# RMSNorm statistics taken tile by tile inside the residual projection, and the norm's scale moved from ScalarE to VectorE

**Trace summary.** How to read it: one execution, slowest core, us unless ns; L and a number is a source line. 1 busy time by engine, 2 the same in 40 slices (tenths; PEclk the granted TensorE clock), 3 DMA queues, 4 the chain that set the end, 5 groups by cost and what they waited for, 6 DMA issues and landing times.

```text
span 1647.5 us, 21790 instructions; the slowest of 8 cores (1634.3 to 1647.5 us)
## 1 busy us (share of the span) xinstructions
PE 1381.0 (84%) x7254; PEld 642.0 (39%) x7254; DVE 576.6 (35%) x836; ACT 646.1 (39%) x1063; POOL 174.8 (11%) x186
## 2 busy tenths in 40 slices
PE   3499999866644799999699999686699987999993
PEld 2244444323322344444244444244344433444442
DVE  3312211259896421211322211268444433222113
ACT  1611110289993611110421110488599915111005
POOL 2112001111110022001101011002000000110000
PEclk9599999987766899999899999888699998999996
DMA  8999956648993589568535557546900022655502
GB/s 140 154 154 147 116 53 62 77 57 123 128 159 46 77 111 146 54 61 103 78 51 77 54 53 97 74 88 106 143 1 1 1 39 39 77 61 53 53 1 103
DMA packets 256659, 132.64 MB, mean 81 GB/s; under 512 B 116584, under 2 KB 254496, under 8 KB 256552
## 3 DMA queue, kind: packets, MB, share of 16 engines
q0 software_dynamic: 248160, 119.29, 59.1%
q1 hardware_dynamic: 8392, 11.95, 2.3%
HBM read 244.18 MB, written 6.32 MB: 152 GB/s over the span
## 4 chain that ended last, share of the span: by engine, by line
PE 75%; ACT 9%; DVE 6%; issue 5%; DMA 4%; POOL 0%; SPq 0%; DVEq 0%; ACTq 0%; POOLq 0%
PE t_ps L576 38%; PE t_ps L598 18%; PE t_ps L995 4%; DMA t_slot<-ffn_w_gu 3%; ACT t_hT L526 3%; PE t_ps L996 3%; PE t_ps L978 3%; PE t_ps L507 2%; PE t_ps L642 2%; PE t_ps L1024 2%; PE t_ps L785 2%; DVE t_qkv L866 2%; PE t_ps L685 1%; PE t_ps L447 1%; DMA y<-t_ytok 1%
## 5 line engine op out<-in xcount | busy, mean ns | idle before, releaser
L576 PE MATMUL t_ps<-t_hT,t_slot 128*128 128x512 bf16 x2816 | 619.4, 383 | 38.7 <-ACT t_hT L526 30.5
L576 PEld LDWEIGHTS t_ps<-t_hT,t_slot 128*128 128x128 bf16 x2816 | 276.7, 99 | 375.5 <-issue 51.9
L598 PE MATMUL t_ps<-t_act,t_slot 128*128 128x512 bf16 x1408 | 304.5, 379 | 4.9 <-DVE t_coefg L477 4.9
L583 ACT ACTIVATE t_sg<-t_ps 128x512 f32<-128x512 f32 x176 | 104.8, 597 | 487.6 <-PE t_ps L576 487.6
L585 DVE TENSOR_TENSOR t_act<-t_sg,t_ps 128x512 bf16<-128x512 f32 x176 | 121.1, 688 | 487.9 <-PE t_ps L576 478.1
L505 ACT ACTIVATE t_sq<-t_xT 128x512 bf16<-128x512 f32 x112 | 61.5, 617 | 377.3 <-PE t_ps L507 257.8
L598 PEld LDWEIGHTS t_ps<-t_act,t_slot 128*128 128x128 bf16 x1408 | 137.5, 98 | 171.9 <-issue 6.7
L540 DVE SCALAR_TENSOR_TENSOR t_xT<-t_ps,t_coefg,t_xT 128x512 f32<-128x512 f32 x96 | 67.7, 747 | 305.1 <-PE t_ps L598 266.6
L278 POOL DMA_DIRECT2D t_slot<-ffn_w_gu x88 | 77.1, 887 | 584.1 <-PE t_ps L576 290.7
L988 ACT ACTIVATE t_PT<-t_ps,t_maskb 128x512 bf16<-128x512 f32 x192 | 130.8, 688 | 12.0 <-PE t_ps L978 2.5
L523 DVE TENSOR_TENSOR t_xn<-t_xT,t_rstd 128x512 f32<-128x512 f32 x112 | 76.8, 692 | 67.5 <-ACT t_rstd L514 44.2
(11 more groups left out here) (146 smaller groups left out, 963.3 us busy)
## 6 DMA issues: line engine op xcount, KB each, us to landing
t_slot<-ffn_w_gu POOLq DMA_DIRECT2D x88, 512.0 KB, 9.1
t_slot<-mod_w POOLq DMA_DIRECT2D x36, 1024.0 KB, 15.8
t_slot<-ffn_w_down POOLq DMA_DIRECT2D x32, 704.0 KB, 8.0
t_xtok<-xin SPq DMA_DIRECT2D x8, 512.0 KB, 6.4
t_slot<-lru_w_in POOLq DMA_DIRECT2D x16, 256.0 KB, 5.2
y<-t_ytok SPq DMA_DIRECT2D x8, 512.0 KB, 2.8
t_slot<-att_w_qkv POOLq DMA_DIRECT2D x3, 1024.0 KB, 8.2
t_slot<-lru_w_out POOLq DMA_DIRECT2D x2, 1024.0 KB, 15.3
```

The lines of the kernel that those rows point to most:

```text
L576: kb.emit("pe", [(lambda dc=dc: PE.matmul(pp.t[:], sv[:, dc, g_, jj * 128:(jj + 1) * 128], hT.t[:, dc, tt * 512:(tt + 1) * 512], start=(dc ...
L583: kb.emit("act", lambda: A.activation(out=s_.t[:], in_=pg_.t[:], func=AF.Silu), r=[pg_.b[0]], w=[s_.b[0]])
L598: fns.append(lambda fc=fc, tt=tt: PE.matmul(pp[tt].t[:], sv[:, fc, :], act.t[:, fc, tt * 512:(tt + 1) * 512], start=(fc == 0), stop=(fc == ...
```

**Starting point.**

- time of 3 executions: 1649.68, 1751.95, 1872.03 us (median 1751.95)
- profiled execution: 1648.5 us; span of its slowest core 1647.5 us
- PE (TensorE matmul) busy: 1381.0 us (84% of the span)
- ACT (ScalarE) busy: 646.1 us (39%)
- DVE (VectorE) busy: 576.6 us (35%)
- chain that ended last: PE 75%, ACT 9%, DVE 6%, issue 5%, DMA 4%
- mean granted TensorE clock, by core: 0.908 to 0.919

**Reference program.**

```
def rmsnorm(x, g):
    y = xf * lax.rsqrt(jnp.mean(xf * xf, axis=-1, keepdims=True) + EPS)
    return (y * g.astype(F32)).astype(x.dtype)

def sub_in(x, g, m, sidx):
    shift, scale = m[:, sidx, 0], m[:, sidx, 1]
    return rmsnorm(x, g[sidx]) * (1 + scale[:, None, :]) + shift[:, None, :]

def swiglu(h, w_gu, w_down):
    gt, up = jnp.split(h @ w_gu, 2, axis=-1)
    return (jax.nn.silu(gt) * up) @ w_down

# for each layer
x = x + 0.5 * sub_gate(m, 0) * swiglu(sub_in(x, g, m, 0), w_gu[l, 0], w_down[l, 0])
x = x + sub_gate(m, 1) * mixer(sub_in(x, g, m, 1))       # RG-LRU, or attention
x = x + 0.5 * sub_gate(m, 2) * swiglu(sub_in(x, g, m, 2), w_gu[l, 1], w_down[l, 1])
# at the end
y = rmsnorm(x, final_g)
```

**Patch.** The squares and ones-matmuls move out of `sub_in` into `stats_tile(dc)`. The last projection of every sublayer reserves two PSUM banks (`stats_begin`) and, from the second chunk on, emits the statistics of chunk `do - 1` after the matmuls and residual updates of chunk `do`; those of the last chunk follow the loop. `sub_in` computes the statistics itself only where none are there, which is in the first sublayer. In the normalisation, VectorE's multiply by rstd becomes a `scalar_tensor_tensor` that also multiplies by the scale; ScalarE adds the shift, or in the last norm copies.

```
@@ -488,24 +488,39 @@
 
         sq_top = [kb.alloc(f"sq{i}", [128, 512], BF16) for i in range(4)]
 
+        stats_state = {"st": None}
+
+        def stats_begin():
+            pss = [psn(), psn()]
+            idx = [ps.index(p_) for p_ in pss]
+            for i_ in idx:
+                ps_excl.add(i_)
+            stats_state["st"] = {"pss": pss, "idx": idx, "n": 0}
+
+        def stats_tile(dc):
+            st = stats_state["st"]
+            for tt in range(TT):
+                tsl = slice(tt * 512, (tt + 1) * 512)
+                p = st["pss"][tt]
+                s_ = sq_top[st["n"] % 4]
+                st["n"] += 1
+                kb.emit("act", lambda: A.activation(out=s_.t[:], in_=xT.t[:, dc, tsl], func=AF.Square),
+                        r=[xT.b[dc][tt]], w=[s_.b[0]])
+                kb.emit("pe", lambda: PE.matmul(p.t[:], ones_b.t[:], s_.t[:], start=(dc == 0), stop=(dc == DC - 1)),
+                        r=[s_.b[0], ones_b.b[0]], w=[p.b[0]])
+
         def sub_in(acol, bcol, out_t, out_bufs, acol_buf, final=False, pre_apply=None):
             with kb.scope():
-                sq = sq_top
                 rstd = kb.alloc("rstd", [128, T], F32, nb=TT)
                 xn = [kb.alloc(f"xn{i}", [128, 512], F32) for i in range(2)]
-                sq_i = 0
                 xn_i = 0
-                pss = [psn(), psn()]
-                for dc in range(DC):
-                    for tt in range(TT):
-                        tsl = slice(tt * 512, (tt + 1) * 512)
-                        p = pss[tt]
-                        s_ = sq[sq_i % 4]
-                        sq_i += 1
-                        kb.emit("act", lambda: A.activation(out=s_.t[:], in_=xT.t[:, dc, tsl], func=AF.Square),
-                                r=[xT.b[dc][tt]], w=[s_.b[0]])
-                        kb.emit("pe", lambda: PE.matmul(p.t[:], ones_b.t[:], s_.t[:], start=(dc == 0), stop=(dc == DC - 1)),
-                                r=[s_.b[0], ones_b.b[0]], w=[p.b[0]])
+                if stats_state["st"] is None:
+                    stats_begin()
+                    for dc in range(DC):
+                        stats_tile(dc)
+                st = stats_state["st"]
+                stats_state["st"] = None
+                pss = st["pss"]
                 for tt in range(TT):
                     tsl = slice(tt * 512, (tt + 1) * 512)
                     p = pss[tt]
@@ -513,6 +528,8 @@
                                                         scale=1.0 / D), r=[p.b[0], eps_sb.b[0]], w=[rstd.b[tt]])
                     kb.emit("act", lambda: A.activation(out=rstd.t[:, tsl], in_=rstd.t[:, tsl], func=AF.Exp, scale=-0.5),
                             r=[rstd.b[tt]], w=[rstd.b[tt]])
+                for i_ in st["idx"]:
+                    ps_excl.discard(i_)
                 if pre_apply is not None:
                     pre_apply()
                 for tt in range(TT):
@@ -520,16 +537,16 @@
                     for dc in range(DC):
                         x_ = xn[xn_i % 2]
                         xn_i += 1
-                        kb.emit("dve", lambda: V.tensor_tensor(out=x_.t[:], in0=xT.t[:, dc, tsl], in1=rstd.t[:, tsl],
-                                                               op=ALU.mult), r=[xT.b[dc][tt], rstd.b[tt]], w=[x_.b[0]])
+                        kb.emit("dve", lambda: V.scalar_tensor_tensor(out=x_.t[:], in0=xT.t[:, dc, tsl], scalar=acol(dc),
+                                                                      in1=rstd.t[:, tsl], op0=ALU.mult, op1=ALU.mult),
+                                r=[xT.b[dc][tt], rstd.b[tt], acol_buf], w=[x_.b[0]])
                         if bcol is not None:
                             kb.emit("act", lambda: A.activation(out=out_t[:, dc, tsl], in_=x_.t[:], func=AF.Identity,
-                                                                bias=bcol(dc), scale=acol(dc)),
+                                                                bias=bcol(dc)),
                                     r=[x_.b[0], acol_buf], w=[out_bufs[tt]])
                         else:
-                            kb.emit("act", lambda: A.activation(out=out_t[:, dc, tsl], in_=x_.t[:], func=AF.Identity,
-                                                                bias=0.0, scale=acol(dc)),
-                                    r=[x_.b[0], acol_buf], w=[out_bufs[tt]])
+                            kb.emit("act", lambda: A.copy(out=out_t[:, dc, tsl], in_=x_.t[:]),
+                                    r=[x_.b[0]], w=[out_bufs[tt]])
 
         def sub_in_std(pre_apply=None):
             sub_in(lambda dc: coef.t[:, 0, dc:dc + 1], lambda dc: coef.t[:, 1, dc:dc + 1], hT.t, hT.b, coef.b[0],
@@ -601,6 +619,9 @@
                     kb.emit("pe", fns, r=[sl.b[0], act.b[0], act.b[1]], w=[pp[0].b[0], pp[1].b[0]])
                     for tt in range(TT):
                         resid_update(pp[tt], do, tt)
+                    if do >= 1:
+                        stats_tile(do - 1)
+                stats_tile(DC - 1)
 
         def lru(l):
             sub_in_std(pre_apply=lambda: make_coef(l, 1, 1.0))
```

**Predicted.** TensorE was taken to bound the stretches on both sides of each boundary. Six boundaries (about 10 us), seven norms (about 6) and the last norm (1 more) made 17 us of 1648.5: 1632 us, range 1618 to 1745.

**Effect.** The edit saved 1.0% of the run time.

The changed kernel takes 1631.6 us (median of 8 executions, 1630.4 to 1632.98). The kernel before took 1649.74 us beside it, the median of 8 executions of which three were disturbed (up to 1872.03 us) and are left out of the ratio. The ratio is 0.9897, with a 95% interval of 0.9885 to 0.991: 1.0%, or 17.0 us, faster.

A forecast was written before the change was run, and what follows sets the result against it.

The forecast's parts named there:

- its two terms: Statistics moved into the projections, about 10 us over six boundaries; scale folded in the norms, about 6 us plus 1 us.
- only the last tile's work would be left at a boundary: Boundary between sublayers: two updates (1.41 us) and two squares (0.53 us each), about 2.3 us with hand-overs, not 6.8.
- twelve ones-matmuls would lengthen the projection: Projection before a boundary: twelve of sixteen ones-matmuls add 0.25 us each, 3.0 us at most; a boundary gains 1.5, perhaps 2.
- the fold saves 0.8 us in each norm: Norms: ScalarE's step shortens 0.1 us per tile, eight tiles ahead of the first matmul; about 6 us in seven norms.
- 1 us more in the last: Last norm: all sixteen tiles count for the shorter ScalarE step, so it saves 1 us more.
- VectorE stays hidden behind ScalarE: Norm, with the scale folded into VectorE's multiply: VectorE's work still hides behind ScalarE's; no time put on it.
- the sum: Whole kernel: gains at the boundaries and in the norms add up to 17 us of 1648.5, or 1.0%, giving 1632 us.
- the clock gives nothing: TensorE after the boundaries: its idle stretch hardly shrinks, so no gain of clock is expected.
- The rival: Four feed-forward layers: slower TensorE restart doubles the first 64 matmuls (15.45 us), adding 62 us, 1694 us; slower by over 2%: 0.08.

**Why the prediction was right.**

The kernel became 1.0% faster, 17.0 us, as the prediction said (1632 us; 1631.6 measured). The main cause is that the squares no longer wait for the end of the projection: with the statistics moved alone the kernel took 11.7 us less (ratio 0.9929, 0.9916 to 0.9942). The fold of the scale alone gave 3.8 us (0.9977, 0.9968 to 0.9987). Together that is 15.5 us, inside the 14.8 to 19.0 us of the whole change. The total was right; of its two terms the fold of the scale came out at about half.

- *That only the last tile's work would be left at a boundary, 2.3 us where 6.8 stood.* Right: 2.29 us where 6.75 stood, from the last updates to Ln. The terms given for it, 1.41 us and two squares at 0.53, make 2.47 already without hand-overs; the total fits because the second update runs beside the first square (the squares start 0.95 us after the updates and take 1.29 us). The cause was the right one too: with sixteen places for squares instead of four, and the ones-matmuls left behind the projection, the same stretch fell to 3.89 us and the kernel gained 13.2 us (9.9 to 16.5). So what paid was that the squares could run early; the place of the ones-matmuls did not matter beyond the noise of the times.
- *That twelve ones-matmuls would lengthen the projection, 3.0 us at most.* Right, a little high: pairs cost 0.43 us, six of them 2.58. So a feed-forward gains 6.75 - 2.29 - 2.58 = 1.88 us; the chain shows 1.85 to 1.87. The prediction had 1.5, perhaps 2, and 10 us in all; the statistics alone measured 11.7.
- *That the fold saves 0.8 us in each norm and 1 us more in the last, 7 us in all.* This is the mis-sized term. From Ln's table load to the next projection the time fell by 0.43 us, from 11.30 to 10.87; in the last norm, from Ln's table load to the last tile, by 0.53 us, from 17.44 to 16.91; and the fold alone gave 3.8 us (2.1 to 5.3). The first of the seven norms did not hold TensorE up in the kernel before: its first gate and up matmul waited for the transfer of the weights. ScalarE's operation did get shorter as supposed, from 812 to 723 ns. The Trainium skill, page "ScalarE: Activation LUTs", section "What ACT_TABLE_LOAD costs", states that each operand read from memory per partition adds about 93 ns to an ACTIVATE; the trace agrees, with 89 ns here. In the last norm, where the operation also became a copy, the difference is 102 ns.
- *The step that failed under that term: "VectorE stays hidden behind ScalarE".* Before, ScalarE ran without a pause, one tile every 0.907 us, and VectorE waited. After, VectorE's operation takes 751 ns instead of 692, and over two buffers the two engines wait for each other in turn, 0.16 to 0.19 us every two tiles. Two tiles then take one operation of each engine and the two hand-overs between them (0.15 us from VectorE's end to ScalarE's start, 0.11 back): 0.75 + 0.72 + 0.26 = 1.73 us, so 0.865 us for one. Before, the same sum with these hand-overs, (0.69 + 0.81 + 0.26) / 2 = 0.88 us, lay under ScalarE's own 0.907. With four buffers in the changed kernel the waits vanish, a tile takes 0.80 us and Ln to the next projection 10.56 us, though VectorE's operation is as long. So with two buffers 0.31 us of the predicted 0.8 were lost at each boundary.
- *That the sum still met the time* is in part luck. The terms missed in opposite directions, the statistics 1.7 us better and the fold 3.2 us worse. In the two traces the stretches that the change touches give 14.3 us, the statistics 7.45 + 2.00 + 2.15 = 11.6 (the 2.15 at attention) and the fold 1.72 + 0.43 + 0.53 = 2.7. Another 3.2 of the 17.4 us lie where the change has little to do: 1.47 us in the start up to the first gate and up matmul, and 1.77 us in the output behind the last norm. Over six traces, changed or not, that start takes between 78.9 and 81.8 us and the output between 18.1 and 20.4 us, so a difference of this size in one pair of traces is not counted for the change. What lies between the 15.5 us of the two parts and the 17.0 us of the whole stays open; the intervals allow for it.
- *That the clock gives nothing.* Right. TensorE's granted clock had been at half speed, its 1.2 GHz level, in the first 3 us of the projection after the idle stretch (10.86 us before, 10.29 after), and still is (0.50 in both traces). The rival, a slower restart of TensorE that doubles the first 64 matmuls of a projection, did not come: behind the recurrent block they take 16.23 us where they took 15.45, and between 15.63 and 16.54 over four other kernels with and without each part.
- *The range.* Its upper end, 1745 us, was taken from the spread of the kernel before, up to 1872.03 us; the eight executions of the changed kernel spread over 2.6 us. Had none of the gains come, the sum would have stayed at 1648.5 us.

**What to carry to other kernels.**

When a reduction over a finished tensor stands at the end of a stage, look at what really keeps it there: here it was four scratch buffers, read off from a group of twelve operations that starts only when the last matmul ends, and work that moves into the bound engine's stream is paid for there (2.58 of the 4.46 us taken from a boundary). When work goes from the slower to the faster of two engines that share two buffers, don't take the saving of the slower one as the gain: here, once neither engine ran without a pause, the time of a tile was half the sum of both operations and both hand-overs, 0.865 us, and four buffers brought it to 0.80. Before moving work into the bound engine's stream, try more scratch buffers: with sixteen of them alone at five of the six boundaries, and the sums left where they were, this kernel gained 13.2 us (9.9 to 16.5), where moving the statistics gained 11.7 (9.6 to 13.8).

**What the runs showed that was not expected.**

- VectorE's float32 operation on 128x512 took 692 ns with two tensors and 751 ns with a scale per partition added. With a constant in its place (128x1024, in the recurrent block) both operations take the same, 1226 ns.
- Sixteen ones-matmuls in a row, each with a wait for its own square, start 0.27 us apart at full granted clock (1.00), though fourteen of the squares were done; inside a long stream of matmuls a pair costs 0.43 us, 0.215 each. What makes the difference was not tried.
- ScalarE's squares, of 617 ns, start 0.52 us apart, (6.35 - 0.62) / 11, while its norm steps, of 723 ns, start 0.80 us apart even with four buffers and nothing to wait for. Operations of the first kind overlap, those of the second leave 0.08 us between them; which property makes the difference was not tried.
